# Gated one-hot rows: one VectorE operation per token in place of a grouped comparison and a GpSimd product

### Which function is being tuned?

```python
def peer_ffn(h, lw):
    ...
    idx, gate = peer_route(hf, lw['peer_w_q'], lw['peer_sub_keys'])   # idx = ia * 128 + ib
    ...
    def one_block(args):
        hi, ii, gi = args
        act = jax.nn.gelu(jnp.einsum('td,thkd->thk', hi, eu[ii]).astype(jnp.float32), approximate=False)
        return jnp.einsum('thk,thkd->td', (act * gi).astype(hi.dtype), ev[ii])
```

### Which lines change?

VectorE makes each token's row of A in one operation with two per-partition scalars: the row of numbers is compared with the token's `ia` and the outcome is multiplied by its gate. There are eight such operations of 64 columns for a group, and the last one signals TensorE. GpSimd's loop and the semaphore between VectorE and GpSimd are gone. The comparison for B, TensorE's products and ScalarE's copies stay as they are.

```diff
-                def gate_rows(it, j):
-                    pool.wait_ge(oh_step, it * 4 + (33 * half + j + 1))
-                    oh = at(OHA + (j % 2) * 8 * HALF, 8 * HALF).rearrange("p (t a) -> p t a", a=HALF)
-                    gate = arena[:, bass.ds(it * 32 + (IDX + 2 * T + 8 * j), 8)].unsqueeze(2).broadcast_to([P, 8, HALF])
-                    nc.gpsimd.tensor_tensor(oh, oh, gate, ALU.mult).then_inc(oha_ready, 1)
...
                     if not lead:
                         dve.wait_ge(pe_job, it * 8 + (PJ[wb + 2 * j] - 3))
-                    oh = at(OHA + (j % 2) * 8 * HALF, 8 * HALF).rearrange("p (t a) -> p t a", a=HALF)
-                    ia = arena[:, bass.ds(it * 32 + (IDX + 8 * j), 8)].unsqueeze(2).broadcast_to([P, 8, HALF])
-                    V.tensor_tensor(oh, cst(C_IOTA + half * HALF, HALF).unsqueeze(1).broadcast_to([P, 8, HALF]), ia,
-                                    ALU.is_equal).then_inc(oh_step, 1)
-
+                    col = lambda i, t: arena[:, bass.ds(it * 32 + (IDX + i * T + 8 * j + t), 1)]
+                    for t in range(8):
+                        ins = V.tensor_scalar(at(OHA + ((j % 2) * 8 + t) * HALF, HALF), cst(C_IOTA + half * HALF, HALF),
+                                              col(0, t), col(2, t), ALU.is_equal, ALU.mult)
+                    ins.then_inc(oha_ready, 1)
                     V.tensor_tensor(at(OHB + (j % 2) * 8 * P, 8 * P).rearrange("p (t b) -> p t b", b=P),
```

More of the change, by code:

```diff
@@ L332, in build @@
         eg_ready, convs_ready = sem("eg_ready"), sem("convs_ready")
-        mg_step, oh_step = sem("merge_step"), sem("onehot_step")
+        mg_step = sem("merge_step")
         def wait_done(eng, n):
@@ L1328, in _ @@
             pool.dma_start(at(XT, KT * T), xT).then_inc(x_again, 16)
-            for half in range(2):
-                def gate_rows(it, j):
-                    pool.wait_ge(oh_step, it * 4 + (33 * half + j + 1))
-                    oh = at(OHA + (j % 2) * 8 * HALF, 8 * HALF).rearrange("p (t a) -> p t a", a=HALF)
-                    gate = arena[:, bass.ds(it * 32 + (IDX + 2 * T + 8 * j), 8)].unsqueeze(2).broadcast_to([P, 8, HALF])
-                    nc.gpsimd.tensor_tensor(oh, oh, gate, ALU.mult).then_inc(oha_ready, 1)
[L1337 to L1340, removed]
             pool.wait_ge(y_added, 516)
```

### What did one profiled run look like?

The page is one execution under the profiler, slowest core; times in us unless marked ns, Lnnn a source line. Parts: engine busy times, 40 slices in busy tenths (PEclk is TensorE's granted clock), DMA queues, the critical chain, the costliest instruction groups (busy, mean ns, idle before and its releaser), DMA issues.

```text
span 3393.9 us, 63208 instructions
## 1 busy us (share of the span) xinstructions
PE 3112.1 (92%) x23603; PEld 2921.9 (86%) x23603; DVE 1973.4 (58%) x3888; ACT 1291.3 (38%) x2225; POOL 190.1 (6%) x203
## 2 busy tenths in 40 slices
PE   6999899799999998922899999999889999999989
PEld 6999689499755787922799999999889999999979
DVE  4477466422233235488766666666766666666654
ACT  4455320122222024411544444444444444444444
POOL 0000110000000000002400000000330000000000
PEclk8999899599999999966999999999999999999989
DMA  5555200356576444400155455455225554545543
GB/s 192 177 184 180 85 1 8 127 199 245 200 250 214 185 160 148 173 0 0 70 180 184 177 182 182 177 185 175 73 99 176 184 179 180 184 175 185 178 148 125
DMA packets 82022, 519.76 MB, mean 153 GB/s; under 512 B 9186, under 2 KB 9458, under 8 KB 28914
## 3 DMA queue, kind: packets, MB, share of 16 engines
q1 hardware_dynamic: 69394, 468.36, 38.8%
q0 software_dynamic: 11360, 45.61, 3.7%
q10 hardware_dynamic: 1152, 4.19, 0.3%
HBM read 508.74 MB, written 9.39 MB: 153 GB/s over the span
## 4 chain that ended last, share of the span: by engine, by line
PE 88%; DVE 7%; POOL 2%; SPq 2%; issue 1%; ACT 0%; DMA 0%; POOLq 0%; DVEq 0%; ACTq 0%
PE ps L551 23%; PE ps L552 23%; PE ps L553 22%; PE ps L915 3%; PE ps L858 3%; PE ps L869 3%; PE ps L978 2%; POOL arena L1335 2%; PE ps L732 1%; SPq L465 1%; PE ps L611 1%; DVE arena L1865 1%; PE ps L546 1%; PE ps L720 1%; PE ps L603 1%
## 5 line engine op out<-in xcount | busy, mean ns | idle before, releaser
L551 PE MATMUL ps<-split 128*128 128x264 f32 x6288 | 1798.0, 286 | 53.9 <-DVE split L393 53.9
L552 PE MATMUL ps<-split 128*128 128x264 f32 x6288 | 1789.7, 285 | 0.0
L553 PE MATMUL ps<-split 128*128 128x264 f32 x6288 | 1784.7, 284 | 0.0
L393 DVE TENSOR_TENSOR split<-arena,split 128x512 fp32r<-128x512 f32 x1568 | 1078.6, 691 | 956.9 <-ACT split L388 954.1
L388 ACT ACTIVATE split<-arena 128x512 fp32r<-128x512 f32 x1568 | 987.8, 632 | 1401.5 <-PE ps L553 1401.1
L551 PEld LDWEIGHTS ps<-split 128*128 128x128 f32 x6288 | 1187.9, 189 | 73.9 <-issue 36.2
L552 PEld LDWEIGHTS ps<-split 128*128 128x128 f32 x6288 | 1188.3, 189 | 0.8
L553 PEld LDWEIGHTS ps<-split 128*128 128x128 f32 x6288 | 1183.6, 188 | 0.3
L1910 DVE TENSOR_TENSOR arena<-arena,ps 128x264 f32<-128x264 f32 x512 | 216.4, 423 | 5.9 <-PE ps L553 5.9
L1335 POOL TENSOR_TENSOR arena<-arena 128x512 f32<-128x512 f32 x66 | 121.7, 1844 | 1264.6 <-DVE arena L1865 1264.6
L978 PE MATMUL ps<-arena 128*128 128x128 f32 x1056 | 140.3, 287 | 38.9 <-POOL arena L1335 38.8
(11 more groups left out here) (299 smaller groups left out, 1696.4 us busy)
## 6 DMA issues: line engine op xcount, KB each, us to landing
arena<-in_wd SPq DMA_DIRECT2D x280, 1024.0 KB, 4.8
arena<-in_vd SPq DMA_DIRECT2D x128, 1024.0 KB, 4.8
arena<-in_kx POOLq DMA_DIRECT2D x32, 512.0 KB, 6.4
arena<-in_kx SPq DMA_DIRECT2D x32, 512.0 KB, 4.5
arena<-in_vx SPq DMA_DIRECT2D x32, 512.0 KB, 4.3
arena<-in_vx POOLq DMA_DIRECT2D x32, 512.0 KB, 4.4
arena<-in_state POOLq DMA_DIRECT2D x8, 512.0 KB, 6.7
o_ss<-arena ACTq DMA_DIRECT2D x8, 512.0 KB, 7.5
```

The lines of the kernel that those rows point to most:

```text
L393: nc.vector.tensor_tensor(ckl(q), at(WR + (s % 4) * D_MODEL + q * QW, QW), as_f32(ckh(q)), ALU.subtract).then_inc(lo_ready, 1)
L551: mm(out, wh, xh, start=start, stop=False)
L552: mm(out, wh, xl, start=False, stop=False)
L553: return mm(out, wl, xh, start=False, stop=stop)
```

### What were the times without the change?

| | |
|---|---|
| median of 3 runs | 3400.16 us (3391.89 to 3400.8) |
| span of the profiled execution | 3393.9 us |
| TensorE busy | 3112.1 us (92%) |
| VectorE busy | 1973.4 us (58%) |
| ScalarE busy | 1291.3 us (38%) |
| GpSimd busy | 190.1 us (6%) |

### What did the forecast say?

VectorE was to bound the stretches: 1.42 us for eight short operations plus 1.14 us gave 2.56 us a group against 2.60; unseen operand costs made it 2.75, adding 10 us over 66 groups: 3410 us, range 3388 to 3448.

### Did it help?

New time over old: 1.0062, so slower.

The changed kernel took 3418.82 us (median of 6 runs, 3412.52 to 3423.46), the kernel before 3400.48 us beside it: a ratio of 1.0062, with a 95% interval of 1.0047 to 1.0076. It is slower by 0.6%, some 18 to 21 us. Times of one and the same kernel fall into two clusters about 8 us apart (the kernel before into 3391.7 to 3394.9 and 3399.7 to 3403.1 us), and a median can land in either, so a comparison is read from its ratio and interval and not from the quotient of two medians.

What follows compares the result with a forecast made beforehand.

Steps and rivals of the forecast that it cites:

- the ring: Two 90 us stretches, before: VectorE compares, GpSimd and TensorE multiply, then VectorE refills one of two buffers; 2.60 us a group.
- the 1.86 us: GpSimd's multiplication for each group of eight tokens, counted as 1.86 us of the ring that the change takes out.
- VectorE becomes the bound: Both stretches, after the change: VectorE's own work sets the pace, 2.56 us a group, likeliest 2.75 us with unseen operand costs.
- The short operation: VectorE's operation of 64 columns, eight a group: estimated 257 ns long, 0.18 us each after overlap, 1.42 us for eight.
- the second column and the run-time addresses: Costs of each short operation left out of the 2.56 us sum: likeliest 0.02 to 0.03 us an operation.
- The way to the other side: Short operations every 0.13 us, TensorE pacing at about 2.3 us, 20 us saved: 3380 us; faster by over 0.3%: 0.22.

### Why was the prediction right in its direction, and short in its size?

**The main cause.** The kernel got slower because VectorE became what paces the two stretches, at 2.92 us a group of eight tokens where the ring of VectorE, GpSimd and TensorE had taken 2.60 us. A group's eight short operations take 1.79 us of VectorE, 0.224 us each, and 0.061 us of that is the second column operand, the gate. With the gate's column left out, or replaced by a constant with the multiplication kept, the eight took 1.30 us and a group 2.44 us, and the kernel took 3394.04 us without the gate against 3394.79 us before (ratio 0.9983, 0.9971 to 0.9996): the loss was gone. Two stretches that each grew from 86 to 96.3 us are 20.3 us, and the measured ratio of 1.0062 is 21 us.

**What held the pace before.** The prediction had it that before, a ring over two buffers, with GpSimd's 1.86 us in it, set 2.60 us a group, and not TensorE. The traces bear this out as far as they go: before, VectorE waited 0.57 us for TensorE in a group, and TensorE waited 19.4 us for GpSimd in the first stretch; after, VectorE waited 2.3 us for TensorE in all 66 groups. What the prediction took as one cost, the 1.86 us, looks in part like a wait: GpSimd's product ended 0.9 us after VectorE's other comparison had ended, whenever it had started (the last section has the rows). With both steps grouped on VectorE alone, so GpSimd out of the ring at 2.34 us of VectorE a group, the kernel took 3384.39 us, 0.39% less than before. No run changed GpSimd's share of the ring alone.

**VectorE becomes the bound.** The prediction said that with GpSimd gone VectorE's own work would set the pace, and this was right. In 1605 to 1690 us of the changed kernel VectorE was busy 83.35 of 85 us. With two of the eight operations left out, a stretch shrank by 13.4 us to 82.9 us: what is taken off VectorE comes off the time.

**The short operation.** The prediction put a one-column operation at 0.18 us and took 0.02 to 0.03 us more as likeliest for what it could not see, the second column and the run-time addresses. This is the term that was mis-sized. One column measured 0.1625 us and the second column 0.061 us, which makes 0.224 us, so 2.92 us a group and not 2.75, and about 20 us over both stretches and not the 10 us of the 3410 us forecast. The measured 3418.82 us lies in the range of 3388 to 3448 us. The addresses had no part in it: groups with fixed addresses took the same 1.79 us. The two errors were opposite, 0.18 us for 0.1625 and at most 0.03 us for 0.061, so it is partly luck that the forecast came within 9 us of the measured time.

**The way to the other side.** The strongest way to a gain that the prediction gave, short operations that follow each other every 0.13 us, with 2.2 us of VectorE a group and 3380 us, did not come; even with one column they took 0.1625 us. But a gain, of about 13 us, was there in another form: with GpSimd's step done by VectorE as one operation of 512 columns, which took 0.60 us, the kernel came to 3384.39 us (ratio 0.9961, 0.9946 to 0.9976).

**Why grouping wins.** Most of the time of a short operation does not depend on its length. In the kernel before, an operation with one column operand was followed after 0.20 us at 128 columns and after 0.26 us at 256:

```profile
450.02 0.29 DVE L1527 TENSOR_SCALAR arena<-arena 128x128 f32<-128x128 f32 x1
450.22 0.35 DVE L1528 TENSOR_SCALAR arena<-arena 128x256 f32<-128x256 f32 x1
450.48 0.16 DVE L1525 RECIPROCAL arena<-arena 128x2 f32<-128x2 f32 x1
```

With the 0.1625 us measured at 64 columns, an estimated 0.13 us of each operation is independent of the length, the second column adds 0.061 us, and eight operations pay this eight times. A grouped operation of two inputs pays for its start once: a comparison of 512 columns undisturbed was followed after 0.61 us, one of 1024 columns after 1.13 to 1.14 us, so about 0.53 us for 512 columns, and about 0.08 us that does not depend on the length. The Trainium skill, in "Vector Engine (DVE) Microarchitecture Reference", section "Measured stream behaviour on trn2", gives 1.0417 ns a column and about 75 ns an instruction after overlap; by that, an estimate is 608 and 1142 ns for 512 and 1024 columns, and the trace agrees for these grouped operations, with 0.61 and 1.13 to 1.14 us.

### What carries over to other kernels?

Fusing two grouped steps into one operation per row can lose when the row is short beside the operation's own start: here eight fused operations of 64 columns took 1.79 us, and two plain grouped ones of 512 columns about 1.20 us. When a step is moved off a helper engine, add up the engine that receives it, operation by operation, against the pace that the ring had. Take the price of an operation from one with the same kinds of operands; here a second column read per partition was worth 27% of the short operation.

### What did the runs show of the hardware beyond that?

VectorE and GpSimd held each other up in the kernel before. VectorE's grouped comparison, 512 columns of two inputs, took 0.68 to 0.70 us in the kernel in which GpSimd has no part, and 0.69 to 0.70 us in the six groups of the kernel before in which no product of GpSimd was running when it started. In the other 60 groups it took 0.80 to 1.53 us. Start of the first stretch, timeline of VectorE and GpSimd in the kernel before:

```profile
1582.76 0.69 DVE L1865 TENSOR_TENSOR arena<-arena 128x512 f32<-128x512 f32 x1
1583.37 1.22 DVE L1868 TENSOR_TENSOR arena<-arena 128x1024 f32<-128x1024 f32 x1
1583.67 1.82 POOL L1335 TENSOR_TENSOR arena<-arena 128x512 f32<-128x512 f32 x1 [463.47 <-DVE arena L1865]
1584.50 1.53 DVE L1865 TENSOR_TENSOR arena<-arena 128x512 f32<-128x512 f32 x1
```

And later in that stretch, just ahead of the group whose comparison started at 1633.51 us and took 0.88 us:

```profile
1631.73 1.21 DVE L1868 TENSOR_TENSOR arena<-arena 128x1024 f32<-128x1024 f32 x1
1631.98 1.86 POOL L1335 TENSOR_TENSOR arena<-arena 128x512 f32<-128x512 f32 x1 [0.72 <-DVE arena L1865]
```

The first product ended at 1585.49 us, and the comparison, started 0.99 us before that, ended 0.54 us after it. The later product ended at 1633.84 us, and the comparison started 0.33 us before that ended 0.55 us after it. So it was in all 60 groups: the comparison ended 0.54 to 0.56 us after the product, whenever it had started, as if most of its work had waited for the product's end. The product fared alike with VectorE's other comparison, of 1024 columns: all 66 products started while it ran and ended 0.89 to 0.91 us after it, at durations of 1.54 to 1.96 us. So about half of GpSimd's 1.86 us looks like waiting. The Trainium skill, in "SBUF — State Buffer", section "SBUF: two separate sides", states that the two engines share a pair of ports, which one holds for a whole instruction, also where VectorE's instruction has two SBUF inputs and GpSimd's reads SBUF. These rows agree with that. No run here ran the product with VectorE idle, so its time alone, by these rows an estimated 0.9 us, stays open.
